# Block 0 of the first layer for tiles 5 to 8 moved from pass 1 into pass 0, with the two projections' weights loaded in turns

### Which function is being tuned?

```python
h = x
h = h + 0.5 * swiglu(rms_norm(h, ffn1_norm), w_gate1, w_up1, w_down1)      # "layer 0" FFN, D_FF = 2816
u = rms_norm(h, mix_norm) @ w_in                                          # 1024 -> 1280: q | k | v | pool
a = window_attention(q, k, v, sink)                                       # 8 heads, 2 kv heads, +-128 tokens
p = multiscale_pool(pc, w_pool, pool_scale)                               # 4 groups of 128 channels
h = h + concat([a, p]) @ w_out
h = h + 0.5 * swiglu(rms_norm(h, ffn2_norm), w_gate2, w_up2, w_down2)      # "layer 1" FFN
out = rms_norm(h, final_norm)

def swiglu(x, w_gate, w_up, w_down):
    return (silu(x @ w_gate) * (x @ w_up)) @ w_down
```

### What was edited?

In pass 0 the gate and up products of tiles 5 to 8 (pass 1) for chunks 0 to 5 are computed from the same WGU buffers as those of tiles 0 to 4: chunks 0 to 3 for the first tiles, then 0 to 3 for tiles 5 to 8, then chunk 4 for both and chunk 5 for both. Their down products of block 0 stand behind those of the first tiles, from one load of WD. Pass 1 then has blocks 1 to 3 only, and neither loads nor computes block 0. The hidden features of the moved part lie in HID2, in the memory of SC, the attention scores, which are not in use in pass 0. Tiles 5 to 8 are loaded right behind the first four weight chunks, and their norms are placed among the first chunks. The loads of WIN start at unit 14.6 of pass 0 instead of 55.59, and those of WOUT are in pass 0 in turns with them instead of in pass 1. The bf16 copies of all six chunks of block 0 are written in pass 0 and no others of layer 0; of the rest, four instead of two chunks wait for pass 3. WGU and WD buffers are numbered by loads instead of by pass and chunk.

```diff
--- before.py
+++ after.py
@@ -29,6 +29,33 @@
 NPASS = len(PASSES)
 
 
+def reused(s, b):
+
+    return s == 1 and b == 0
+
+
+GU_LOADS = [(s, c) for s in range(NPASS) for b in range(4) for c in BLOCKS[b] if not reused(s, b)]
+WD_LOADS = [(s, b) for s in range(NPASS) for b in range(4) if not reused(s, b)]
+
+
+def gu_number(s, c):
+    return GU_LOADS.index((0, c) if reused(s, 0) and c in BLOCKS[0] else (s, c))
+
+
+def wd_number(s, b):
+    return WD_LOADS.index((0, b) if reused(s, b) else (s, b))
+
+
+def last_up(n):
+    s, c = GU_LOADS[n]
+    return ("up", 1, c, 0) if s == 0 and c in BLOCKS[0] else ("up", s, c, len(pass_groups(s)) - 1)
+
+
+def last_down(n):
+    s, b = WD_LOADS[n]
+    return ("down", 1, 0, pass_tiles(1)[-1], 1) if (s, b) == (0, 0) else ("down", s, b, pass_tiles(s)[-1], 1)
+
+
 def first_tiles(g):
 
     return list(range(0, 5)) if g == 0 else list(range(4 * g + 1, min(NT, 4 * g + 5)))
@@ -64,14 +91,14 @@
 
 
 AT = {
-    "gu0": (1, 1, 0, 1, 0, 0, 1, 1, 0, 0, 1, 1, 3, 1, 1, 1, 0, 1, 1, 3, 1, 1),
+    "gu0": (0, 0, 0, 0, 0, 0, 1, 1, 3, 1, 1, 1, 3, 1, 1, 3, 1, 1, 3, 1, 1, 1),
     "gu1": (5, 4, 4, 2, 3, 3, 5, 3, 3, 3, 2, 3, 5, 3, 3, 4, 5, 3, 3, 4, 4, 4),
     "wd0": (0, 1, 1, 3),
     "wd1": (1, 3, 5, 4),
-    "win": (55.59, 7.41),
-    "wout": (0.41, 2.84),
-    "tables": 84.93,
-    "pool": 94.01,
+    "win": (14.6, 12.4),
+    "wout": (20.4, 12.4),
+    "tables": 104.93,
+    "pool": 112.01,
     "gfin": 27.35,
     "through": (3.8, 10.79),
     "start0": 1.26,
@@ -141,15 +168,28 @@
 def units(s):
 
 
+    def chunk(ps, c):
+        return [(kind, ps, c, gi) for gi in range(len(pass_groups(ps))) for kind in ("gate", "up")]
+
+    def downs(ps, b):
+        return [("down", ps, b, t, nh) for t in pass_tiles(ps) for nh in range(2)]
+
     out = []
     for b, chunks in enumerate(BLOCKS):
+        if s == 0 and b == 0:
+            for ps, c in ((0, 0), (0, 1), (0, 2), (0, 3), (1, 0), (1, 1), (1, 2), (1, 3), (0, 4), (1, 4), (0, 5), (1, 5)):
+                out += chunk(ps, c)
+            continue
+        if reused(s, b):
+            continue
         for ci, c in enumerate(chunks):
-            for gi in range(len(pass_groups(s))):
-                out.append(("gate", s, c, gi))
-                out.append(("up", s, c, gi))
-            if ci == 0 and (b > 0 or s > 0):
-                ps, pb = (s, b - 1) if b > 0 else (s - 1, 3)
-                out += [("down", ps, pb, t, nh) for t in pass_tiles(ps) for nh in range(2)]
+            out += chunk(s, c)
+            if ci == 0 and (s, b) == (0, 1):
+                out += downs(0, 0) + downs(1, 0)
+            elif ci == 0 and (s, b) == (1, 1):
+                out += downs(0, 3)
+            elif ci == 0:
+                out += downs(s, b - 1) if b > 0 else downs(s - 1, 3)
     if s == NPASS - 1:
         out += [("down", s, 3, t, nh) for t in pass_tiles(s) for nh in range(2)]
     return out
@@ -235,21 +275,24 @@
     yield ("rstd", 4, 0)
     yield ("xn", 4, 0)
     yield ("load_gu", 3)
+    for t in pass_tiles(1):
+        yield ("load_h", t)
     for s in range(NPASS):
         layer, g = PASSES[s]
         fills = units(s)
         places = []
         for x, u in enumerate(fills):
-            if u[0] == "up" and u[3] == len(pass_groups(s)) - 1:
-                places.append((x + 0.1, ("load_gu", s * NCH + u[2] + 4)))
-                for kept_s, kept_c in [divmod(s * NCH + u[2] + 2, NCH)]:
-                    if kept_s < NPASS and gu_keep(kept_s, kept_c):
-                        places.append((x + 0.2, ("keep_gu", kept_s * NCH + kept_c)))
+            if u[0] == "up" and u == last_up(gu_number(u[1], u[2])):
+                n = gu_number(u[1], u[2])
+                places.append((x + 0.1, ("load_gu", n + 4)))
+                if n + 2 < len(GU_LOADS) and gu_keep(*GU_LOADS[n + 2]):
+                    places.append((x + 0.2, ("keep_gu", n + 2)))
                 for kept_b in range(4):
-                    if u[2] == BLOCKS[kept_b][3] and wd_keep(s, kept_b):
-                        places.append((x + 0.3, ("keep_wd", s * 4 + kept_b)))
-            if u[0] == "down" and u[3] == pass_tiles(u[1])[-1] and u[4] == 1:
-                places += [(x + 0.1 + 2.1 * part, ("load_wd", u[1] * 4 + u[2] + 1, part)) for part in range(3)]
+                    if u[2] == BLOCKS[kept_b][3] and (s, kept_b) in WD_LOADS and wd_keep(s, kept_b):
+                        places.append((x + 0.3, ("keep_wd", wd_number(s, kept_b))))
+            if u[0] == "down" and u == last_down(wd_number(u[1], u[2])):
+                n = wd_number(u[1], u[2])
+                places += [(x + 0.1 + 2.1 * part, ("load_wd", n + 1, part)) for part in range(3)]
             if u[0] == "down" and u[2] == 3 and u[4] == 1 and PASSES[u[1]][0] == 1:
                 t = u[3]
                 places += [(x + 0.5, ("sq", t, 3)), (x + 1.0, ("rstd", t, 3)), (x + 3.1, ("final", t)),
@@ -258,10 +301,14 @@
                     places.append((x + 12, ("load_h", t + HS)))
         if s == 0:
             places += [(0.5, ("flip", 3, 0)), (1.5, ("flip", 4, 0))]
-            places += [(7.2, ("load_wd", 0, 0)), (8.2, ("load_wd", 0, 1)), (9.2, ("load_wd", 0, 2)), (AT["tables"], ("load_const", 3)), (AT["pool"], ("load_const", 1))]
+            for i, t in enumerate(pass_tiles(1)):
+                places += norm_steps(t, 0, 6.4 + 1.9 * i)
+            places += [(2.1 + 3 * n, ("keep_gu", n)) for n in range(2) if gu_keep(*GU_LOADS[n])]
+            places += [(12.3, ("load_wd", 0, 0)), (17.3, ("load_wd", 0, 1)), (22.3, ("load_wd", 0, 2)), (AT["tables"], ("load_const", 3)), (AT["pool"], ("load_const", 1))]
             places += [(AT["win"][0] + AT["win"][1] * i, ("load_win", i)) for i in range(8)]
+            places += [(AT["wout"][0] + AT["wout"][1] * i, ("load_wout", i)) for i in range(8)]
         if s == 1:
-            places += [(2.5, ("scale_pool",)), (AT["gfin"], ("load_const", 4))] + [(AT["wout"][0] + AT["wout"][1] * i, ("load_wout", i)) for i in range(8)]
+            places += [(2.5, ("scale_pool",)), (AT["gfin"], ("load_const", 4))]
         through = [j for j, item in enumerate(THROUGH) if item[0] == s]
         for i, j in enumerate(through):
             x = AT["through"][0] + (len(fills) - AT["through"][1]) * i / len(through)
@@ -285,17 +332,14 @@
                 k = max(i for i in range(len(room)) if room[i] <= w)
                 places.append((k + (w - room[k]) / (room[k + 1] - room[k]) - 0.001, st))
 
-        nxt = s + 1 if s == 0 else s + 1 if layer == 1 and s + 1 < NPASS else None
+        nxt = s + 1 if layer == 1 and s + 1 < NPASS else None
         if nxt is not None and PASSES[nxt][0] == 0:
             new = pass_tiles(nxt)
-            first = 40.0 if s == 0 else 6.0
+            first = 6.0
             room = len(fills) - 8.0 - first
             for i, t in enumerate(new):
                 x = first + room * i / len(new)
-                if nxt > 1:
-                    places.append((max(0.0, x - 6.0), ("load_xs", t)))
-                else:
-                    places.append((x - 16.0, ("load_h", t)))
+                places.append((max(0.0, x - 6.0), ("load_xs", t)))
                 places += norm_steps(t, 0, x)
 
         if s + 1 < NPASS and hosted(s + 1) is not None and 1 <= hosted(s + 1) <= 6:
@@ -418,6 +462,7 @@
         QT = sb("QT", [128, 2, 4, 128], BF16)
         KT = sb("KT", [128, 6, 128], BF16)
         SC = sb("SC", [128, 8, 385], F32)
+        HID2 = SC[:].rearrange("p a b -> p (a b)").bitcast(BF16)[:, 0:3072].rearrange("p (c n) -> p c n", c=6)
         P = sb("P", [128, 8, 388], BF16)
         NM = sb("NM", [128, 2, 8], F32)
         DEN = sb("DEN", [128, 2, 8], F32)
@@ -469,28 +514,25 @@
         def nth(*key):
             return place[key] + 1
 
-        def gu_number(s, c):
-            return s * NCH + c
-
         def h_ready(t):
             return (h_first[t], 16) if t < 5 else (h_in[t % HS], 16 * len(range(t % HS if t % HS > 4 else t % HS + HS, t + 1, HS)))
 
 
         def gu_ready(n):
-            cast = gu_cast_load(*divmod(n, NCH))
-            k = len([m for m in range(n % 4, n + 1, 4) if gu_cast_load(*divmod(m, NCH)) == cast])
+            cast = gu_cast_load(*GU_LOADS[n])
+            k = len([m for m in range(n % 4, n + 1, 4) if gu_cast_load(*GU_LOADS[m]) == cast])
             return (gu_cast if cast else gu_in)[n % 4], 16 * k
 
         def gu_stored(n):
-            return gu_kept[n % 4], 16 * len([m for m in range(n % 4, n + 1, 4) if gu_keep(*divmod(m, NCH))])
+            return gu_kept[n % 4], 16 * len([m for m in range(n % 4, n + 1, 4) if gu_keep(*GU_LOADS[m])])
 
         def wd_ready(n):
-            cast = wd_cast_load(*divmod(n, 4))
-            k = len([m for m in range(n + 1) if wd_cast_load(*divmod(m, 4)) == cast])
+            cast = wd_cast_load(*WD_LOADS[n])
+            k = len([m for m in range(n + 1) if wd_cast_load(*WD_LOADS[m]) == cast])
             return wd_cast if cast else wd_in, 48 * k
 
```

(63 more changed lines are left out.)

### What did one profiled run look like?

One profiled execution on the slowest core, in us unless ns is written; L12 is line 12 of the kernel. 1 busy time (PEld: TensorE's weight loads), 2 busy tenths in 40 slices (PEclk: granted clock), 3 DMA queues, 4 the chain that ended last, 5 costly groups with the idle time before them and its releaser, 6 DMA issues.

```text
span 2324.8 us, 40344 instructions; the slowest of 8 cores (2299.4 to 2324.8 us)
## 1 busy us (share of the span) xinstructions
PE 2252.8 (97%) x12755; PEld 1129.8 (49%) x12980; DVE 1362.2 (59%) x2356; ACT 793.8 (34%) x1532; POOL 463.4 (20%) x821
## 2 busy tenths in 40 slices
PE   5999999999999999999999999999999999999998
PEld 3565544445444455445454445444454455554443
DVE  3456664466644666556754576645765467667644
ACT  2123541234422344124541144312443125534311
POOL 2122331222311222002210032101321012213100
PEclk9999999999999999999999999999999999999999
DMA  8999878889777944545335453354524454333343
GB/s 168 191 178 233 175 172 163 147 225 241 174 212 169 288 138 137 183 158 185 102 125 179 148 172 111 118 172 146 193 95 144 152 179 156 119 109 120 121 170 126
DMA packets 131852, 377.30 MB, mean 162 GB/s; under 512 B 12336, under 2 KB 12848, under 8 KB 131648
## 3 DMA queue, kind: packets, MB, share of 16 engines
q1 hardware_dynamic: 93056, 261.13, 33.9%
q0 software_dynamic: 38160, 113.56, 24.8%
q10 hardware_dynamic: 432, 0.02, 0.0%
HBM read 395.89 MB, written 51.38 MB: 192 GB/s over the span
## 4 chain that ended last, share of the span: by engine, by line
PE 91%; DMA 4%; issue 2%; ACT 1%; DVE 1%; POOL 0%; DVEq 0%; ACTq 0%; POOLq 0%; SPq 0%
PE ps L603 49%; PE ps L617 25%; PE ps L716 5%; PE ps L641 4%; PE ps L646 2%; DMA WGU<-wgu 2%; PE ps L628 2%; PE ps L681 2%; PE ps L669 1%; DMA WGU<-wgu1b 1%; PE ps L693 1%; DMA WD<-wd 0%; PE ps L658 0%; DMA XS<-x 0%; ACT XN L751 0%
## 5 line engine op out<-in xcount | busy, mean ns | idle before, releaser
L603 PE MATMUL ps<-XNT,WGU 128*128 128x512 bf16 (+2 forms) x5848 | 1260.5, 369 | 27.9 <-DMA WGU<-wgu 11.4
L603 PEld LDWEIGHTS ps<-XNT,WGU 128*128 128x128 bf16 x5984 | 577.0, 98 | 636.3 <-issue 63.2
L617 PE MATMUL ps<-WD,HID 128*128 128x512 bf16 x2743 | 634.4, 381 | 7.6 <-DMA WD<-wd 2.8
L736 ACT ACTIVATE TH<-ps 128x512 f32<-128x512 f32 (+1 forms) x374 | 213.2, 570 | 1009.5 <-PE ps L603 1009.4
L822 DVE SCALAR_TENSOR_TENSOR SG<-TH,ps 128x512 bf16<-128x512 f32 (+1 forms) x374 | 244.2, 653 | 413.5 <-ACT TH L736 412.7
L839 DVE SCALAR_TENSOR_TENSOR H<-ps,H 128x512 f32<-128x512 f32 x512 | 348.3, 688 | 203.2 <-PE ps L617 198.3
L617 PEld LDWEIGHTS ps<-WD,HID 128*128 128x128 bf16 x2816 | 270.8, 98 | 328.8 <-issue 26.9
L827 DVE TENSOR_TENSOR HID<-ps,SG 128x512 bf16<-128x512 f32 (+1 forms) x374 | 246.8, 660 | 149.6 <-PE ps L603 124.1
L1044 POOL TENSOR_SCALAR SS<-SS 128x1 f32<-128x1 f32 x128 | 37.5, 293 | 1059.3 <-ACT JUNK L743 1056.6
L793 ACT ACTIVATE P<-SC,NM 128x385 bf16<-128x385 f32 (+1 forms) x256 | 153.6, 603 | 91.5 <-DVE NM L895 90.6
L890 DVE SCALAR_TENSOR_TENSOR SC<-ps,MASK 128x384 f32<-128x384 f32 (+1 forms) x256 | 127.9, 541 | 47.9 <-PE ps L669 47.6
(11 more groups left out here) (76 smaller groups left out, 1233.8 us busy)
## 6 DMA issues: line engine op xcount, KB each, us to landing
WGU<-wgu2b SPq DMA_DIRECT2D x144, 512.0 KB, 3.6
WGU<-wgu1b SPq DMA_DIRECT2D x136, 512.0 KB, 4.2
WGU<-wgu POOLq DMA_DIRECT2D x72, 512.0 KB, 9.1
WD<-wd2b SPq DMA_DIRECT2D x69, 512.0 KB, 4.5
WD<-wd1b SPq DMA_DIRECT2D x61, 512.0 KB, 5.6
WD<-wd POOLq DMA_DIRECT2D x30, 512.0 KB, 9.6
out<-H POOLq DMA_DIRECT2D x28, 512.0 KB, 6.2
H<-x POOLq DMA_DIRECT2D x27, 512.0 KB, 7.5
```

The lines of the kernel that those rows point to most:

```text
L603: i = e.matmul(out=PS[bank(*s)][:, 0:nn], lhsT=w[:, 0 if kind == "gate" else 1, k, :], rhs=XNT[ps % 2][:, k, o:o + nn], start=(k == 0), st ...
L617: i = e.matmul(out=PS[bank(*s)][:], lhsT=HID[:, hid_slot(ps, c), li * 128:(li + 1) * 128], rhs=WD[:, ci, nh * 512:(nh + 1) * 512], start=( ...
L736: e.activation(out=TH[:, k % 2, 0:nn], in_=PS[bank(*s)][:, 0:nn], func=AF.Tanh, scale=0.5).then_inc(tanh_done, 1)
```

### What were the times without the change?

| | |
|---|---|
| time, median of 3 runs | 2324.51 us (2323.16 to 2471.64) |
| profiled execution | 2326.43 us, its span 2324.8 us on the slowest core |
| cores | 2299.4 to 2324.8 us, granted TensorE clock 0.991 to 0.997 |
| PE busy | 2252.8 us (97%), 12755 matmuls |
| DVE, ACT, POOL busy | 1362.2 us (59%), 793.8 us (34%), 463.4 us (20%) |
| DMA | 377.30 MB, mean 162 GB/s |

### Did it help?

Change in run time: +0.41%.

The changed kernel takes 2334.27 us (median of 5 runs, 2330.32 to 2337.54) against 2323.16 us: the ratio is 1.0041, 95% interval 1.0029 to 1.0052. The ratio and its interval leave out one slow execution of the kernel before, of 2471.64 us. The kernel is slower by about 10 us (11.1 us by the medians, 9.5 us by the ratio) where 7 us less were forecast.

What follows compares the result with a forecast made beforehand. TensorE was taken to set the time nearly everywhere, so only idle time and clock could be won. From 2324.5 us, 12.3 us removed and 5 us added gave about 2317 us, with a range of 2307 to 2328.

Steps and rivals of the forecast that it cites:

- The wait that goes: Start of pass 0: TensorE's 8.65 us wait for the seventh chunk's weights disappears; with the clock, 12.3 us won.
- The step that four chunks of tiles 5 to 8 would give the loads room: Start of pass 0: products needing no new weights give the weight loads about 20 us of room.
- The clock's 3.7 us: Start of pass 0: clock at 0.87 and 0.89 of full speed returns to full, winning about 3.7 us.
- The norms of tiles 5 to 8: Start of pass 0: these tiles must be loaded, normed and turned by about 41 us; a late tile holds TensorE; 2 us added.
- The loads: WOUT's loads in pass 0 and two more float32 chunks in pass 3, less reloading in pass 1: 1 us added.
- The squeezed mixing: Pass 1: mixing of tiles 0 to 3 squeezed between three quarters of the FFN work, DVE below full; 2 us added.
- The slower end that was named: Tiles 5 to 8 late with ScalarE blocked, pass 1 mixing holding TensorE some 6 us for each of four tiles: about 2336 us.

### Why was the prediction wrong?

The forecast was 2317 us, 7 us less than before; measured were 2334.27 us against 2323.16 us.

Below, the time lost up to a step is the moment at which the step starts, less the products that TensorE has ahead of it at 2.4 GHz. It is the mean over the slower core of each pair, in one execution. The step that ends the start is the first down product; tile 0's final norm comes near 500 us.

**The main cause.** The change takes away one wait at the start, of 8.65 us for a weight load, and puts the norms of tiles 5 to 8 into the same stretch. They cost more than the wait had: TensorE waited four times for them, 4.45 + 1.22 + 0.40 + 1.92 us on the slowest core, and its clock fell again. The kernel before lost 33.0 us up to the first down product and the changed kernel 37.0 us. A variant whose first norms of tiles 5 to 8 read rows that are already on the core, and take row scales that are already there instead of summing squares, lost 25.7 us; the scaling, turn and copy of these rows stayed in it. So the win at the start was real, 7.3 us, and the norms took 11.3 us, of which 2 us may be the execution's own (two variants with the same norms lost 35.0 and 35.1 us). That variant ran at 1.0018 (0.9995 to 1.0040) of the time before instead of 1.0041 (1.0029 to 1.0052), and by tile 0's final norm 9.4 of the 13.6 us that the changed kernel had lost were not lost. Even so nothing was won: against the 7.3 us stood 5.3 us more lost than before from there to the first input projection, and 6.2 us more from there to tile 0's final norm.

**The wait that goes, forecast at 12.3 us with the clock behind it.** The step that four chunks of tiles 5 to 8 would give the loads room was right. No wait for a WGU load stood there in the changed kernel. The clock's 3.7 us did not go with it, since TensorE now idled for another reason: behind its wait of 4.45 us the granted clock was 0.74 at 40 to 60 us, which costs 3.8 us. Even with the squares left out, when the granted clock was 1.00 from 40 to 60 us, the start won 7.3 us and not 12.3 us: TensorE still waited 1.89 us for the turned copy of tile 8's rows, and part of the low clock of before lay behind the first down product (65.0 us).

**The norms of tiles 5 to 8, forecast at 2 us.** This term failed most: the norms cost 9 to 11 us. The forecast took them for a matter of when the rows land. Landing was the smaller part: with rows that are already on the core the start lost 1.5 to 3.5 us less. The larger part was the chain itself, shown by then leaving out its sums, with which another 7.8 us went, 6.9 of them behind the first of these norms. Per tile the chain has the square, 1.04 us, and its read-out, 0.19 us, on ScalarE, two GpSimd steps for which ScalarE idled 1.2 us, and the scaling, 1.15 us; with the gates' tanh between them one tile took 3.4 to 4.1 us. The list gives each 1.9 units, about 2 us of products. The trace of the kernel before had the numbers of that chain; I did not lay them end to end. ScalarE's later work, the gates' tanh, did not pass it, and neither did GpSimd's loads: in the changed kernel the first WD load is issued behind the last of these steps.

```profile
50.88 0.57 POOL L1084 TENSOR_TENSOR RS<-SS,POWER 128x1 f32<-128x1 f32 x1
51.40 0.79 POOL L1004 DMA_DIRECT2D WD<-wd  x1
```

That is GpSimd's timeline of the slowest core; the DMA engines were 24% busy from 40 to 50 us. The Trainium skill ("TensorE: Matmul & The Clock Gate", section "Architectural detail: the array is 16× 32×32, not 1× 128×128") says that the queues of ScalarE, VectorE and GpSimd are strictly first in, first out. The traces agree: 51.40 us for the load behind the step at 50.88 us, and 23.22 us once the steps were left out. The idle DMA is not owed to this list alone: without the steps it was 4% busy from 40 to 50 us, since chunk 4's load must wait until one of the four WGU buffers is free, behind the first chunk of tiles 5 to 8 (49.77 us). TensorE did not wait for that load. The slowest core without the steps (from:to and length in us, then busy us of TensorE, its weight loads, VectorE, ScalarE and GpSimd, the granted clock, the DMA's busy share, GB/s):

```profile
40.00:50.00 10.00, 8.11 (x60) 5.02 (x58) 5.90 (x9) 2.31 (x4) 0.23 (x1) 1.00 0.04 10
50.00:60.00 10.00, 10.00 (x49) 4.61 (x47) 3.82 (x6) 1.79 (x3) 3.32 (x6) 1.00 0.77 97
```

**The loads, forecast at 1 us.** Between the first down product and the first input projection the changed kernel lost 4.7 us more than the kernel before. Chunk 12, queued behind 3 MB of WD and pieces of WIN and WOUT, made TensorE wait 4.64 us on the slowest core. With WIN and WOUT put back where they had been that wait was gone on all eight cores, but pass 1 then waited 5.8 to 8.2 us for its float32 chunks and the whole took 1.0058 of before. With both late in pass 0 a wait of 3.8 to 6.1 us came at the first chunk of pass 1, and the whole took 1.0074. The DMA was not near full in the first 200 us only, as the page before had been read: in both kernels its engines were still 82% busy from 225 to 500 us on the slowest core. These loads had no free place among those tried; the error was to cost them as an average over the pass instead of asking which load stands in front of which.

**The squeezed mixing, forecast at 2 us.** It cost about 4 us, known only roughly. In the kernel before with only the mixing of pass 1 put into the last 73% of its room, 23.6 us were lost between the first input projection and tile 0's final norm instead of 19.8 us; the changed kernel lost 24.7 us, and the variants with the same mixing and no WOUT load in pass 1 22.7 to 26.0 us. DVE was not full, as forecast, but the share is no measure of this: the waits are steps of one tile's chain (XN 2.68 us, PT 1.53 us, P 1.38 us) that the products between them no longer cover. The same run lost 9.6 us more where pass 1 ran its products without mixing between them and outran its weights, so its total (1.0069 of before) is no measure of the mixing.

**The slower end that was named** (late tiles and a mixing chain of 6 us for each of four tiles, 2336 us) has nearly the measured time, and late tiles with ScalarE blocked were part of what happened, but its make-up was not the measured one: the mixing cost about 4 us in all, and the chain of the norms was not in it. That the two times are close is luck. The range, up to 2328 us, left no room for it.

**What stays open.** The three stages add up to 13.6 us on the later core of each pair in one execution. The rest of the kernel took 1.9 us less than before, and the medians differ by 11.1 us. No run has all three causes removed at once. The changed kernel was in none of the variants' rounds, and the two variants that differ by the sums alone ran on different chips. Their intervals (1.0036 to 1.0061 with the sums, 0.9995 to 1.0040 without) still overlap a little; what carries the main cause beside them is the moment of the first down product, 87.7 us with the sums and 79.9 us without. Leaving the sums out also lets the first WD load go 25 us earlier; the two are not told apart, though TensorE waited for no WD load there in either variant. Untested is whether a wider spacing of these steps in the list would have hidden the chain, and whether the rows would have landed sooner without the four stores of bf16 copies, 0.5 MB each, that stand beside their loads from 15.7 to 34.6 us.

### What carries over to other kernels?

When work is pulled into a stretch to cover a load, lay the whole serial chain that must come with it (here square, two small GpSimd steps, scaling, turn, copy) end to end at its measured durations, once per tile, and hold it against the work it must hide behind; its share of any one engine says nothing. Look also at what stands behind that chain in each engine's list, above all the issues of later loads. And where the DMA is near full for a long stretch, moving a load can just move its wait, as it did in both tries here: judge it by the sum of waits up to the end of that stretch.

### What did the runs show of the hardware?

One core of each pair (0,1), (2,3), (4,5), (6,7) was 10 to 22 us later than the other in every one of five executions of the changed kernel, and which one it was changed from run to run; in the profiled execution of before it was cores 0, 3, 5 and 6, by 10 to 21 us. The time of the slowest core thus came from the later half each time. The Trainium skill ("HBM Reference", its opening lines) says that HBM is shared between NeuronCore pairs. The traces agree with the pairing, and with the place: of the profiled execution's gap of 17.8 us between the two halves (2333.4 to 2315.6 us), 13.2 us were there by tile 0's final norm (498.3 to 485.1 us), in the stretch where the DMA engines are busiest (82% from 225 to 500 us on the slowest core). That the two cores contend for it is not shown by a run of its own.
